# Where the SBUF tensors begin: small ones first, large ones at multiples of 512 bytes

## The chip, the cores and the metric

One Trainium2 chip, of whose eight NeuronCores the kernel uses one. The metric is the device time of one execution in microseconds (us). TensorE is PE in the profile (its weight loads are PEld), VectorE is DVE, ScalarE is ACT, GpSimd is POOL, SyncE is SP.

## The reference

The kernel computes three blocks in a row for a sequence of 256 tokens with 2048 features, in float32:

```python
for i in range(2):                                   # first_block
    h = pool_mixer(x, ...) if i == 0 else dilated_attention(x, ...)
    x = layer_norm(ALPHA * x + h, ln_mix_g[i], ln_mix_b[i])
    x = layer_norm(ALPHA * x + relu(x @ w_up[i])**2 @ w_down[i], ln_mlp_g[i], ln_mlp_b[i])
...                                                  # second_block, one layer
proj = rmsnorm(x) @ w_in                             # state-space input, q, kv, key with rotation
y = concat(rmsnorm(s5_group(u)), rmsnorm(mla_group(c_q, c_kv, k_pe)))
h = x + y @ w_out
h = h + (silu(conv(gate)) * conv(val)) @ w_down      # gate, val from rmsnorm(h) @ w_up
out = rmsnorm(h)
```

Nearly all the arithmetic is products of the 256 tokens with weight matrices that are each read once, some 590 MB in all. The hidden widths are 8192 in both mlp parts and 5632 (twice that for gate and value) in the last part.

## The kernel before

**Weights.** All matrices lie in HBM as one row of chunks of 128 partitions x 2048 float32 (1 MiB), in the order of use. SyncE loads chunk after chunk (`load`, L454) into one of four slots of `raw`. ScalarE copies the slot into `whi` with type fp32r, which is its high part (`hi1`, L544). VectorE subtracts, `wlo = raw - whi` (`lo1`, L1066), and thereby also frees the slot of `raw` for the next load. The activations are split in the same way (`xhi` and `xlo`, the halves of `x_pair`). A float32 product is then three fp32r matmuls.

**Products.** In the "up" direction (also for q, k, v and the projections) a tile of 128 x 128 weights is the stationary operand and 256 tokens of an activation are the moving one: `three`, L1879 to L1881, 256 columns each, called by `tile`, `quad_tile` and `pair_first`. In the "down" direction 128 tokens of the activation are stationary and a row of 512 weights moves: `rows_tile`, L1927 to L1929, 512 columns each. `project_kv` also has a form in which 128 columns of weights move (L2264 to L2266). Results go to PSUM; VectorE adds the down results to the residual `resid` (L1104).

**Order.** Each engine has its own hand-written program, and semaphores join them: a slot of `whi` and `wlo` is converted again when PE has used it (`chunk_used`), a slot of `raw` is loaded again when VectorE has made `wlo` (`lo_ready`). The stages are pooling mixer, mlp, attention, attention output, mlp, mixer (state space and latent attention), gated part with convolution. The loops run over groups of 512 hidden features, whose up product for the next group stands before the down product of this one.

**SBUF.** In each partition `raw`, `whi` and `wlo` take 32 KiB each and `resid` 16 KiB. Small tensors (features, constants, tables, statistics) take 18.1 KiB. Everything else lies in an arena: a base, and hand-given offsets in KiB from it (`at`), so that tensors with disjoint lifetimes share space. The lines of this are:

```python
        raw = sb("raw", [P, SLOTS, CW])
        whi = sb("whi", [P, SLOTS, CW], F32R)
...
        arena = (nc.sbuf_base + 31) // 32 * 32

        def at(name, kib, shape, dt=F32):
            return nc.alloc_sbuf_tensor_at(name, shape, dt, offset=arena + int(kib * 1024))
...
        win_a = at("win_a", 65, [P, 4, PAD + T])
        win_b = at("win_b", 69.25, [P, 4, PAD + T])
```

`sb` takes the next free bytes, from a multiple of 32 on. `nc.sbuf_base` is the first free byte; it is 1121 before the first tensor.

Of the kernel before, what the change touches and what calls it, by code (L numbers as in the profile page):

```python
# [14 lines left out]
F32R = mybir.dt.float32r  # L15
# [5 lines left out]
P = 128  # L21
T = 256
D = 2048
# [4 lines left out]
SLOTS = 4  # L28
CW = 2048
# [128 lines left out]
def build(nc, x_t, x_rows, gain_rows, weights, ssm_compact, ssm_skip, features, consts, dist_table, ssm_lam, positions, out):  # L158
    with ExitStack() as ctx:
# [3 lines left out]
        def sb(name, shape, dt=F32, scope=ctx):  # L163
            return scope.enter_context(nc.sbuf_tensor(name, shape, dt))


        raw = sb("raw", [P, SLOTS, CW])
        whi = sb("whi", [P, SLOTS, CW], F32R)
        wlo = sb("wlo", [P, SLOTS, CW], F32R)
        resid = sb("resid", [P, 2, D])  # L170
        feat = sb("feat", [P, N_FEAT])
        const = sb("const", [P, N_CONST])
        ones = sb("ones", [P, P])
# [19 lines left out]
        row_max = sb("row_max", [P, 2])  # L193
        row_den = sb("row_den", [P, 2])
        m_max, m_den = row_max, row_den


        arena = (nc.sbuf_base + 31) // 32 * 32
# [2349 lines left out]
```

## Time and profile before

| | |
|---|---|
| Time, median of 3 runs | 3390.26 us (3387.9 to 3401.41) |
| Span of the profiled execution, first to last instruction | 3391.1 us |
| PE busy | 3290.7 us, 97% |
| DVE, ACT, POOL busy | 1970.8 us (58%), 1458.4 us (43%), 337.2 us (10%) |
| Moved by DMA | 613.49 MB, mean 181 GB/s |
| Mean granted TensorE clock | 0.988 of full speed |

The profile is of one execution, which isn't one of the three timed ones; only its span is known. Busy PE means that a matmul was somewhere in the array: matmuls overlap, so the duration of one (284 ns for 256 columns) is longer than the distance from its start to the next start. The distance between starts has to be read from the timeline.

### The profile page before, as it was taken

To read this page: it belongs to the slowest core of one execution; us is meant where nothing else is said; L and a number is where in the kernel's file an instruction comes from. 1 tells how busy PE (TensorE), PEld (TensorE's weight loads), DVE (VectorE), ACT (ScalarE), POOL (GpSimd) and SP (SyncE) were. 2 spreads that over 40 slices of the span, in tenths; PEclk is the share of its full clock that TensorE was granted. 3 is DMA by queue.
4 is the path that set the end of the run, shared out by engine and by line. 5 is a ranking of instruction groups with operands and counts; after the bars stand their busy time and mean duration, and the time that the engine had idled before them with its cause. 6 is when DMAs were issued, how large, how long until landed. Compare 5 with 4: busy or idle time off the path is not lost.

```text
span 3391.1 us, 54551 instructions
## 1 busy us (share of the span) xinstructions
PE 3290.7 (97%) x22384; PEld 3042.5 (90%) x22384; DVE 1970.8 (58%) x1727; ACT 1458.4 (43%) x1287; POOL 337.2 (10%) x478
## 2 busy tenths in 40 slices
PE   7899999999999999999999999989999999999999
PEld 7888999999989999998999999979887999999997
DVE  7756555555565443556555555576756656665666
ACT  4335444444444433345444344435564544444443
POOL 1301323333230000000000000004200000000000
PEclk9999999999999999999999999999999999999999
DMA  6355555556544544445555555535334555555553
GB/s 261 141 181 206 199 195 198 203 195 204 194 165 180 182 154 151 168 180 224 186 186 186 186 186 186 186 124 217 124 132 149 199 186 186 186 186 186 184 187 112
DMA packets 117693, 613.49 MB, mean 181 GB/s; under 512 B 14480, under 2 KB 45264, under 8 KB 47184
## 3 DMA queue, kind: packets, MB, share of 16 engines
q1 hardware_dynamic: 94640, 594.79, 49.1%
q10 hardware_dynamic: 22944, 17.10, 1.5%
q8 instruction: 87, 1.43, 0.2%
q14 instruction: 22, 0.18, 0.0%
HBM read 599.26 MB, written 12.58 MB: 180 GB/s over the span
## 4 chain that ended last, share of the span: by engine, by line
PE 93%; DVE 4%; ACT 2%; issue 1%; DMA 1%; SPq 0%; POOL 0%; DVEq 0%; ACTq 0%; POOLq 0%
PE ps L1879 18%; PE ps L1881 18%; PE ps L1880 18%; PE ps L1927 12%; PE ps L1929 12%; PE ps L1928 12%; DVE wlo L1066 1%; DMA raw<-weights 1%; ACT whi L544 0%; PE ps L2006 0%; PE ps L2203 0%; DVE row_stats L1115 0%; PE ps L2117 0%; PE ps L2099 0%; PE ps L2106 0%
## 5 line engine op out<-in xcount | busy, mean ns | idle before, releaser
L1066 DVE TENSOR_TENSOR wlo<-raw,whi 128x2048 fp32r<-128x2048 f32 (+2 forms) x572 | 1255.5, 2201 | 1095.6 <-ACT whi L544 1094.4
L544 ACT ACTIVATE whi<-raw 128x2048 fp32r<-128x2048 f32 (+2 forms) x572 | 1044.0, 1832 | 1589.1 <-PE ps L1881 1010.0
L1879 PE MATMUL ps<-x_pair,whi 128*128 128x256 f32 x5104 | 1451.5, 284 | 44.1 <-DVE wlo L1066 26.7
L1880 PE MATMUL ps<-x_pair,whi 128*128 128x256 f32 x5104 | 1447.7, 284 | 4.0 <-issue 4.0
L1881 PE MATMUL ps<-x_pair,wlo 128*128 128x256 f32 x5104 | 1449.6, 284 | 0.0
L1879 PEld LDWEIGHTS ps<-x_pair,whi 128*128 128x128 f32 x5104 | 971.5, 190 | 48.5 <-issue 40.6
L1880 PEld LDWEIGHTS ps<-x_pair,whi 128*128 128x128 f32 x5104 | 970.4, 190 | 6.2 <-issue 4.4
L1881 PEld LDWEIGHTS ps<-x_pair,wlo 128*128 128x128 f32 x5104 | 970.0, 190 | 0.0
L1927 PE MATMUL ps<-whi,hid_hi 128*128 128x512 f32 x1280 | 506.3, 396 | 0.0
L1929 PE MATMUL ps<-whi,hid_lo 128*128 128x512 f32 x1280 | 505.0, 395 | 0.0
L1928 PE MATMUL ps<-wlo,hid_hi 128*128 128x512 f32 x1280 | 504.8, 394 | 0.0
L1104 DVE TENSOR_TENSOR resid<-resid,ps 128x1024 f32<-128x1024 f32 x167 | 203.8, 1220 | 192.6 <-PE ps L1929 189.9
L1929 PEld LDWEIGHTS ps<-whi,hid_lo 128*128 128x128 f32 x1280 | 241.0, 188 | 56.4
L1927 PEld LDWEIGHTS ps<-whi,hid_hi 128*128 128x128 f32 x1280 | 241.1, 188 | 54.7 <-DVE resid L1104 0.2
L1928 PEld LDWEIGHTS ps<-wlo,hid_hi 128*128 128x128 f32 x1280 | 241.2, 188 | 54.6
L391 POOL TENSOR_TENSOR scan_room<-state,hop 128x64 f32<-128x64 f32 (+3 forms) x20 | 9.8, 491 | 1336.3 <-ACT state L880 1334.9
L1713 DVE SCALAR_TENSOR_TENSOR conv<-ps,feat,conv 128x255 f32<-128x255 f32 (+1 forms) x176 | 72.5, 474 | 2.7
L1838 POOL TENSOR_TENSOR c_wide<-job_tmp 64x160 f32<-64x160 f32 x64 | 62.2, 972 | 4.9
L1849 POOL TENSOR_TENSOR inner_out<-inner_out,lag_out 128x256 f32<-128x256 f32 x16 | 11.8, 738 | 495.3 <-ACT lag_out L638 485.4
L1838 POOL TENSOR_TENSOR b_wide<-job_tmp 64x128 f32<-64x128 f32 x64 | 56.3, 879 | 4.9
L776 ACT ACTIVATE qkv_t<-ps 128x768 f32<-128x768 f32 x24 | 19.5, 812 | 76.7 <-PE ps L1881 76.7
L1841 POOL TENSOR_TENSOR b_four<-job_tmp 64x128 f32<-64x128 f32 x64 | 51.0, 797 | 0.0
(353 smaller groups left out, 2512.6 us busy)
## 6 DMA issues: line engine op xcount, KB each, us to landing
raw<-weights SPq DMA_DIRECT2D x539, 1024.0 KB, 4.8
read_tab<-read_tables SPq DMA_DIRECT2D x2, 3072.0 KB, 10.4
raw<-weights SPq DMA_DIRECT2D x8, 640.0 KB, 10.4
drive_tables<-drive_out ACTq DMA_DIRECT2D x16, 256.0 KB, 6.0
read_tables<-c_wide ACTq DMA_DIRECT2D x32, 128.0 KB, 5.9
drive_tab<-drive_tables SPq DMA_DIRECT2D x4, 1024.0 KB, 6.8
x_in<-x_t SPq DMA_DIRECT2D x4, 512.0 KB, 6.5
resid<-x_rows ACTq DMA_DIRECT2D x1, 2048.0 KB, 14.0
```

The costliest lines, as they stand in the source:

```text
L544: act.activation(whi[:, s, 0:width], raw[:, s, 0:width], ACT.Copy).then_inc(hi_ready, 1)
L1066: dve.tensor_tensor(wlo[:, s, 0:width], raw[:, s, 0:width], whi[:, s, 0:width].bitcast(F32), ALU.subtract).then_inc(lo_ready, 1)
L1104: return dve.tensor_tensor(r, r, ps[:, bank:bank + 2, :], ALU.add).then_inc(sem_, n)
L1713: ins = dve.scalar_tensor_tensor(out=o, in0=block_ps(half_)[:, nt, 0:T - lag], scalar=fcol("ffn_conv_w_2", i + tap * (2 * FF2 // P)), in1= ...
L1838: step(pool.tensor_tensor(wide[rows, e, :, :, 16 * g:16 * g + 16], a[rows], b[rows], ALU.add))
L1841: step(pool.tensor_tensor(b_four[rows, e, :, :, 16 * g:16 * g + 16], a[rows, :, STEP - 1:STEP, :].to_broadcast(same), b[rows, :, STEP - 1: ...
L1879: pe.matmul(o, w_hi, x_hi, start=first, stop=False)
L1880: pe.matmul(o, w_hi, x_lo, start=False, stop=False)
L1881: return pe.matmul(o, w_lo, x_hi, start=False, stop=last)
L1927: pe.matmul(o, xh[:, k, t], whi[:, s, c], start=first and j == 0, stop=False)
L1928: pe.matmul(o, xh[:, k, t], wlo[:, s, c], start=False, stop=False)
L1929: ins = pe.matmul(o, xl[:, k, t], whi[:, s, c], start=False, stop=last and j == 3)
```

## The change

The three weight buffers and the residual are allocated after the small tensors and not before them, and ahead of them stands a tensor `to_line`, just large enough that `raw` begins at a multiple of 512 bytes. The three buffers and `resid` are multiples of 512 bytes long, so each of them and the arena behind them begins at one too.

```diff
-        raw = sb("raw", [P, SLOTS, CW])
-        whi = sb("whi", [P, SLOTS, CW], F32R)
-        wlo = sb("wlo", [P, SLOTS, CW], F32R)
-        resid = sb("resid", [P, 2, D])
         feat = sb("feat", [P, N_FEAT])
         const = sb("const", [P, N_CONST])
...
         m_max, m_den = row_max, row_den
+
+        sb("to_line", [P, (-((nc.sbuf_base + 31) // 32 * 32) % 512) // 4])
+        raw = sb("raw", [P, SLOTS, CW])
+        whi = sb("whi", [P, SLOTS, CW], F32R)
+        wlo = sb("wlo", [P, SLOTS, CW], F32R)
+        resid = sb("resid", [P, 2, D])
 
 
         arena = (nc.sbuf_base + 31) // 32 * 32
```

No other line changes.

## Rows read from the trace of the kernel before

**Rows 1.** The page, parts 1 and 2: busy time; tenths in 40 slices.

```profile
PE 3290.7 (97%) x22384; PEld 3042.5 (90%) x22384; DVE 1970.8 (58%) x1727; ACT 1458.4 (43%) x1287; POOL 337.2 (10%) x478
...
PEclk9999999999999999999999999999999999999999
DMA  6355555556544544445555555535334555555553
```

**Rows 2.** The page, part 4: the chain that ended last, by engine and line.

```profile
PE 93%; DVE 4%; ACT 2%; issue 1%; DMA 1%; SPq 0%; POOL 0%; DVEq 0%; ACTq 0%; POOLq 0%
PE ps L1879 18%; PE ps L1881 18%; PE ps L1880 18%; PE ps L1927 12%; PE ps L1929 12%; PE ps L1928 12%; DVE wlo L1066 1%; DMA raw<-weights 1%; ACT whi L544 0%; PE ps L2006 0%; PE ps L2203 0%; DVE row_stats L1115 0%; PE ps L2117 0%; PE ps L2099 0%; PE ps L2106 0%
```

**Rows 3.** The waits: who waited for whom, total us, times, longest us.

```profile
ACT whi L544 <- PE ps L1881: 1010.0, 281, 15.2
...
PE ps L1879 <- DVE wlo L1066: 33.1, 7, 17.0
...
ACT whi L544 <- DMA raw<-weights: 12.8, 5, 4.3
```

**Rows 4.** Instructions of lines L736 and L1372: duration ns min/median/max.

```profile
L736 ACT ACTIVATE pool_hi<-win_b x2: 1042/1051/1060, 80.8 to 139.5; 128x1024 fp32r<-128x1024 f32 x2
L736 ACT ACTIVATE pool_hi<-win_a x2: 1040/1050/1059, 103.5 to 151.1; 128x1024 fp32r<-128x1024 f32 x2
...
L1372 DVE SCALAR_TENSOR_TENSOR win_b<-win_b,u_pad x2: 1215/1217/1219, 79.6 to 133.3; 128x1024 f32<-128x1024 f32 x2
L1372 DVE SCALAR_TENSOR_TENSOR win_a<-win_a,u_pad x2: 1217/1220/1224, 102.2 to 145.5; 128x1024 f32<-128x1024 f32 x2
```

**Rows 5.** The chain from 0 (start, us, what); GB/s in 40 slices of 0:60.

```profile
5.05 20.48 DMA raw<-weights
...
GB/s 0 83 338 342 358 423 422 437 421 437 431 415 431 426 431 407 418 407 447 388 429 408 418 429 200 11 0 0 87 393 393 382 257 388 393 410 109 0 0 11
```

**Rows 6.** Windows: us, busy (count) by engine, PEclk, DMA share, GB/s.

```profile
1016.00:1017.50 1.50, 1.50 (x9) 1.50 (x8) 1.50 (x2) 1.50 (x4) 0.00 (x0) 0.50 1.01 426
```

**Rows 7.** Timeline of PE (start us, us long): at half clock, then full clock.

```profile
1016.02 0.41 PE L1880 MATMUL ps<-x_pair,whi 128*128 128x256 f32 x1
...
1017.52 0.41 PE L1881 MATMUL ps<-x_pair,wlo 128*128 128x256 f32 x1
...
1199.73 0.28 PE L1879 MATMUL ps<-x_pair,whi 128*128 128x256 f32 x1
...
1211.97 0.28 PE L1879 MATMUL ps<-x_pair,whi 128*128 128x256 f32 x1
```

**Rows 8.** Timeline in the last stage; windows of up blocks in two successive groups.

```profile
2959.93 0.28 PE L1879 MATMUL ps<-x_pair,whi 128*128 128x256 f32 x1
...
2965.98 0.28 PE L1879 MATMUL ps<-x_pair,whi 128*128 128x256 f32 x1
...
2951.50:2995.50 44.00, 44.00 (x373) 44.00 (x372) 24.84 (x19) 19.17 (x14) 0.00 (x0) 1.00 0.52 189
3019.50:3063.50 44.00, 44.00 (x369) 44.00 (x368) 24.52 (x19) 19.09 (x14) 0.00 (x0) 1.00 0.53 189
```

**Rows 9.** Timeline of PE in a down product of the first mlp.

```profile
500.69 0.39 PE L1927 MATMUL ps<-whi,hid_hi 128*128 128x512 f32 x1
...
511.85 0.40 PE L1927 MATMUL ps<-whi,hid_hi 128*128 128x512 f32 x1
```

**Rows 10.** Groups by line and form: busy us, mean ns of one, idle before.

```profile
L1879 PE MATMUL ps<-x_pair,whi 128*128 128x256 f32 x5104 | 1451.5, 284 | 44.1 <-DVE wlo L1066 26.7 <-issue 12.4 <-DVE x_pair L1157 3.2
...
L1927 PE MATMUL ps<-whi,hid_hi 128*128 128x512 f32 x1280 | 506.3, 396 | 0.0
...
L1927 PE MATMUL ps<-whi,end_hi 128*128 128x512 f32 x32 | 12.6, 395 | 0.0
```

**Rows 11.** Timeline of PE in `project_kv`, 128 moving columns.

```profile
2433.34 0.28 PE L2265 MATMUL ps<-wlo,ckv_hi 128*128 128x128 f32 x1
...
2434.46 0.27 PE L2266 MATMUL ps<-whi,ckv_lo 128*128 128x128 f32 x1
```

## The prediction

> **What bounds the kernel now.** I read the page's first two parts first: TensorE (PE) is busy 97% of the span and its granted clock is at the top digit in all forty slices, while VectorE, ScalarE and the DMA engines stand at 58%, 43% and about half [rows 1]. Then the chain that ended last: 93% of it is PE, and nearly all of that is six lines, the three matmuls of `three()` (L1879 to L1881, 256 columns each) and the three of `rows_tile()` (L1927 to L1929, 512 columns each). DVE has 4%, ScalarE 2%, DMA 1% [rows 2]. The waits say which way the coupling runs: ScalarE's conversion of weights (L544) waits 1010.0 us for L1881 on PE to let go of a buffer and only 12.8 us for weights to land; PE waits 33.1 us in all for VectorE's low part (L1066) [rows 3]. So the only price that can move this kernel by per cents is the spacing of successive matmuls, and the only place where a transfer is the limit is the start.
>
> **What the change does, worked out from the allocator.** In this program the allocator begins to hand out SBUF at byte 1121 of each partition, and it rounds each tensor up to 32 bytes. Before, `raw` begins at 1152, `whi` at 33920, `wlo` at 66688, `resid` at 99456: each 128 bytes past a multiple of 512. The small tensors follow and end at 134376, so the arena begins at 134400, which is 256 past a multiple of 512. After, the small tensors occupy 1152 to 19688, `to_line` takes the 256 bytes from 19712, and `raw`, `whi`, `wlo`, `resid` and the arena begin at 19968, 52736, 85504, 118272 and 134656: all multiples of 512. Offsets in the arena are all multiples of 256 bytes and nearly all of 512, so their residues move with the base. The small tensors keep their residues exactly, because they again begin at 1152. No instruction, wait, transfer or queue order is added, removed or moved; `to_line` is never read or written. The sum therefore has only prices per access, engine by engine.
>
> **VectorE and ScalarE.** The trace of before has one direct comparison. `win_a` begins at arena + 65 KiB, 256 past a line of 512 bytes, and `win_b` at arena + 69.25 KiB, on one. ScalarE's copy of 1024 elements takes 1040 to 1059 ns from the one and 1042 to 1060 ns from the other [rows 4]. VectorE's pooling step (L1372), with the same operand read and written in place, takes 1217 to 1224 ns on the one and 1215 to 1219 ns on the other [rows 4]. So these starts cost neither engine more than some 5 ns in an operation of 1 us, and which of the two is quicker is within the spread. I take zero for both. If it were not zero it would still lie beside PE, since L544 waits for PE [rows 3]; without that cover the 539 full conversions at L544 at 5 ns each would be 3 us.
>
> **DMA.** In steady state a shorter landing only lengthens a wait for PE. On the path it counts in the first 25 us: the chain holds one DMA piece of 20.48 us from 5.05 us on, while the engines move 407 to 447 GB/s in almost every slice [rows 5]. These transfers already run at that rate with destinations 128 bytes off a line. The bounds: no less than zero gained, and at most one part in 33 of the 20.48 us, 0.6 us; I take zero. The Trainium skill, page "DMA: Bandwidth & Descriptors", section "How a descriptor splits into AXI transactions", says that a descriptor of 256-byte-aligned start is cut into 256-byte transactions and that an unaligned start costs an extra, partly wasted one; stated for reads, it would make 33 of 32 for a row of 8192 bytes that begins 128 bytes off, if it held for the writing side too. By that rule the sum would be 0.6 us lower; by the rate in the rows it stays. Either way it is below what a measurement tells.
>
> **TensorE, the term that matters.** Spacing is taken from matmul starts. At a granted clock of 0.50 the 256-column matmuls start every 213 ns (1016.02 to 1017.52, seven steps) [rows 6, 7], one column per 0.833 ns, so at full clock 256 columns are 106.7 ns and 512 are 213.3 ns of pure streaming. At full clock the trace shows, for 256 columns, 120.0 ns (1199.73 to 1211.97, 102 steps) in one place and 118.6 ns (2959.93 to 2965.98, 51 steps) in another [rows 7, 8]; for 512 columns 232.5 ns (500.69 to 511.85, 48 steps) [rows 9]. So each 256-column matmul carries 12 to 13.3 ns above its columns, each 512-column one 19 ns. Is any of it the start address? There are 15,936 matmuls of 256 columns in the split arithmetic (3 x 5104, and 624 in the smaller groups of the same lines, which read pool_hi, cq_hi, ckv_hi and gelu_hi) and 5,088 of 512 (3 x 1280, and 1,248 in smaller groups, the least of which is that of end_hi) [rows 10]. The whole excess is 15,936 x 12.6 + 5,088 x 19 = 298 us. That is the outer bound of any gain.
>
> Two things in the trace speak for an excess that has nothing to do with addresses. First, in the last stage, where the same code reads the same four slots and the same `x_pair` every time, the block of 372 up matmuls alternates: a window of 44 us holds 373 of them, in the next group 369, and so on in turn over six groups [rows 8]. Two levels from one set of addresses: the level is set by something else. Second, the 128-column matmuls of `project_kv`, whose streaming would take only 53 ns, start every 112 ns (2433.34 to 2434.46, ten steps) [rows 11], so the load of the stationary 128 columns sets a floor of about 111 ns beside which the 256-column matmul has little room: 120 is that floor plus a hand-over. What the trace lacks is a long run of matmuls whose operands begin on a line of 512 bytes, so the address part isn't excluded. The Trainium skill, page "SBUF — State Buffer", section "Specifications (TRN2)", speaks against the change: it gives cachelines of 16 bytes, and every start of before is a multiple of 16 already. By that rule the term is zero; by the reckoning with lines of 512 bytes under the rivals it would be -110 us. I take zero.
>
> **The sum.** Span before 3391.1 us, itself 0.8 us above the median 3390.3 of the runs shown; changes 0 + 0 + 0 + 0. Forecast 3390.3 us. What moves it without any cause in the layout is the pair of levels. Read over all up blocks from 23.8 to 3336.4 us, some 14,100 matmuls, about 60% lie at 118.6 and 40% at 120.0. All at the lower level would give 0.4 x 15,936 x 1.4 ns = 9 us less, 3381; all at the upper one 0.6 x 15,936 x 1.4 ns = 13 us more, 3404. The 3 runs shown spread from 3387.9 to 3401.4, about this size.
>
> **Rivals.** (a) *Lines of 512 bytes cost the array's reads.* A tile of `whi` is 512 bytes per partition; at residue 128 it touches two lines, after the change one. A moving tile of 1024 bytes at residue 256 touches three, then two; a moving row of 2048 bytes of `whi` touches five, then four. If the excess were made of lines, with m per moving and s per stationary line, 3m + 2s = 13.3 and 5m + 2s = 19.0 give m = 2.85 and s = 2.4 ns. The change takes one of each from each matmul, 5.2 ns x 21,024 = 110 us: 3280 us. All of it would show, because ScalarE, VectorE and the DMA have room. For it: the two equations have sensible roots. Against: the two levels at one set of addresses, and the 111 ns floor of a load that the line can't have made alone. Chance 0.06, with 0.01 more for a smaller gain of over 0.5% from any placement.
> (b) *Both of the array's reads now fall in step* (the slower side). Before, `x_pair` lies 100,480 bytes above `whi`, 128 bytes out of phase with it modulo 512; after, 81,920, exactly in phase, and so for `wlo` and for the hidden tiles. If stationary and moving reads that begin in the same phase get in each other's way, each pair pays a further step. The only step in spacing that this trace shows at full clock is 1.4 ns; 15,936 x 1.4 = 22 us: 3412 us. It passes 0.5% (17 us) once 76% of the up matmuls pay it. For it: PE is on the chain everywhere, so any such price adds up. Against: nothing in the trace shows the two reads in each other's way; where the stationary load is the limit and a moving read runs beside each one, the spacing is an even 112 ns [rows 11]. Chance 0.06, with 0.01 more for a fall of most blocks into the upper level together with a late start.
> (c) *The change doesn't do what it says*, for instance if the pad is rounded otherwise and the bases miss the line. The same 3390 us, as no access is dearer; it is part of "same". Chance 0.03.
>
> **How the numbers follow.** No effect, with (c): 0.86, and it gives 3378 to 3404: the lower end is 9 us of levels, 0.6 us of DMA and the 2.4 us by which the fastest run lies under the median, the upper end the 13 us of levels. The rest, 0.14, lies outside on both sides, so the range stays there. A measurement of this kernel can tell about 0.5% (17 us) from no change. Faster by over that: 0.07. Slower: 0.07. Within: 0.86.
>
> **What would show it.** In the profile of the changed kernel the spacing of 256-column matmuls should again be 118.6 or 120.0 ns and of 512-column ones 232.5; L544, L1066, L1104 the same to a few ns; the first weight piece again some 20 us; PE's share of the chain again 93%. Right for the wrong reason would be a shorter excess made up elsewhere. Rival (a) shows as spacings of about 115 and 227 ns in every block from the first on, (b) as 121 ns or more everywhere, and a change of the 111 ns floor in `project_kv` would say that the stationary load is what feels the address. If all of the difference is in how many blocks stand at 120.0, it is the levels and not the layout.

## The result, and the profile after

| | before | after |
|---|---|---|
| Time, median | 3391.7 us (6 runs, 3387.9 to 3401.4) | 3379.6 us (6 runs, 3378.6 to 3380.0) |
| Ratio to before | | 0.9955, 95% interval 0.9940 to 0.9970 |
| Span of the profiled execution | 3391.1 us | 3378.0 us |
| PE busy | 3290.7 us | 3278.7 us |

The kernel became faster by 0.45%, which is less than the 0.5% within which I had called it "same", but clear of the interval. The forecast of no effect was wrong.

The page of the changed kernel, parts 1 and 2, and the chain by engine (all line numbers are higher by two: `three` is L1881 to L1883, `rows_tile` L1929 to L1931):

```profile
PE 3278.7 (97%) x22384; PEld 3054.8 (90%) x22384; DVE 1970.7 (58%) x1727; ACT 1457.7 (43%) x1287; POOL 352.2 (10%) x478
...
PEclk9999999999999999999999999999999999999999
...
PE 92%; DVE 5%; ACT 2%; issue 1%; DMA 1%; SPq 0%; POOL 0%; DVEq 0%; ACTq 0%; POOLq 0%
```

These answer to [rows 1, 2]: PE is busy 12 us less, VectorE and ScalarE are busy as before. GpSimd (POOL) is busy 15 us more, 352.2 against 337.2. It has 0% of the chain in both kernels, so this costs nothing here; no run looks for its cause. In the same way the lines for L736 (now L738) and the first weight piece (start us, us long) answer to [rows 4, 5]:

```profile
L738 ACT ACTIVATE pool_hi<-win_b x2: 1042/1051/1060, 80.8 to 140.9; 128x1024 fp32r<-128x1024 f32 x2
L738 ACT ACTIVATE pool_hi<-win_a x2: 1040/1049/1058, 104.5 to 152.5; 128x1024 fp32r<-128x1024 f32 x2
```

```profile
5.09 20.41 DMA raw<-weights
```

ScalarE is unchanged, and the DMA piece takes 20.41 us where it took 20.48. So the difference is in the spacing of matmuls. The timeline of PE in the changed kernel (start us, us long), first an up product, then a down product, the same places as [rows 7, 9]:

```profile
1202.80 0.28 PE L1882 MATMUL ps<-x_pair,whi 128*128 128x256 f32 x1
...
1208.92 0.28 PE L1882 MATMUL ps<-x_pair,whi 128*128 128x256 f32 x1
```

```profile
500.21 0.39 PE L1929 MATMUL ps<-whi,hid_hi 128*128 128x512 f32 x1
...
511.77 0.39 PE L1929 MATMUL ps<-whi,hid_hi 128*128 128x512 f32 x1
```

The first pair is 51 steps of 120.0 ns. The second is 51 steps of 226.7 ns, where [rows 9] have 232.5. And the weight loads of the up product have become longer. The groups by line and form (busy us, mean ns of one, idle before), one of the kernel before, then two of the changed kernel:

```profile
L1880 PEld LDWEIGHTS ps<-x_pair,whi 128*128 128x128 f32 x5104 | 970.4, 190 | 6.2 <-issue 4.4
...
L1882 PEld LDWEIGHTS ps<-x_pair,whi 128*128 128x128 f32 x5104 | 988.8, 194 | 6.0 <-issue 4.4
...
L1930 PEld LDWEIGHTS ps<-wlo,hid_hi 128*128 128x128 f32 x1280 | 240.5, 188 | 48.5
```

Before, they were at 190 in the up product and 188 in the down product. So there are two effects of opposite sign. To have one number for each, I took, in one profiled execution of every layout of this study, all unbroken stretches of 24 matmuls of one form that read the weights, and averaged their spacing over the whole profile (some 550 such stretches for 256 columns, some 155 for 512; stretches at the lower clock are left out). Before: 119.4 and 232.4 ns. After: 120.1 and 226.9 ns. With the counts of the prediction, 5,088 x 5.5 ns = 28 us are gained and 15,936 x 0.75 ns (the difference before rounding) = 12 us are lost, 16 us in sum; the spans differ by 13.1 us.

### The profile page after: what moved, and what is told of

Same layout as the page of the kernel before. It is cut to its first block, busy times and chain, and to the rows that moved or that the text cites. A ratio compares the mean times of both kernels' runs of the same rounds, so it can differ in the third digit from the quotient of the medians.

```text
span 3378.0 us, 54551 instructions
## 1 busy us (share of the span) xinstructions
PE 3278.7 (97%) x22384; PEld 3054.8 (90%) x22384; DVE 1970.7 (58%) x1727; ACT 1457.7 (43%) x1287; POOL 352.2 (10%) x478
## 4 chain that ended last, share of the span: by engine, by line
PE 92%; DVE 5%; ACT 2%; issue 1%; DMA 1%; SPq 0%; POOL 0%; DVEq 0%; ACTq 0%; POOLq 0%
PE ps L1881 18%; PE ps L1882 18%; PE ps L1883 18%; PE ps L1929 11%; PE ps L1930 11%; PE ps L1931 11%; DVE wlo L1068 1%; ACT whi L546 1%; DMA raw<-weights 1%; PE ps L2008 0%; PE ps L2205 0%; DVE row_stats L1117 0%; PE ps L2119 0%; PE ps L2101 0%; DVE resid L1111 0%
## 5 line engine op out<-in xcount | busy, mean ns | idle before, releaser
L1881 PE MATMUL ps<-x_pair,whi 128*128 128x256 f32 x5104 | 1457.2, 285 | 42.9 <-DVE wlo L1068 25.9
L1883 PE MATMUL ps<-x_pair,wlo 128*128 128x256 f32 x5104 | 1452.5, 285 | 0.0
L1881 PEld LDWEIGHTS ps<-x_pair,whi 128*128 128x128 f32 x5104 | 988.4, 194 | 47.1 <-issue 40.5
L1882 PEld LDWEIGHTS ps<-x_pair,whi 128*128 128x128 f32 x5104 | 988.8, 194 | 6.0 <-issue 4.4
L1883 PEld LDWEIGHTS ps<-x_pair,wlo 128*128 128x128 f32 x5104 | 988.6, 194 | 0.0
L1929 PE MATMUL ps<-whi,hid_hi 128*128 128x512 f32 x1280 | 499.7, 390 | 0.2 <-DVE resid L1106 0.2
L1931 PE MATMUL ps<-whi,hid_lo 128*128 128x512 f32 x1280 | 498.1, 389 | 0.0
L1931 PEld LDWEIGHTS ps<-whi,hid_lo 128*128 128x128 f32 x1280 | 240.3, 188 | 50.1
L1929 PEld LDWEIGHTS ps<-whi,hid_hi 128*128 128x128 f32 x1280 | 240.4, 188 | 49.4 <-DVE resid L1106 0.6
L1840 POOL TENSOR_TENSOR c_wide<-job_tmp 64x160 f32<-64x160 f32 x64 | 71.2, 1112 | 4.9
L1929 PE MATMUL ps<-whi,x_pair 128*128 128x512 f32 x128 | 49.8, 389 | 0.0
```

What stands on the lines that cost most here:

```text
L1840: step(pool.tensor_tensor(wide[rows, e, :, :, 16 * g:16 * g + 16], a[rows], b[rows], ALU.add))
L1881: pe.matmul(o, w_hi, x_hi, start=first, stop=False)
L1882: pe.matmul(o, w_hi, x_lo, start=False, stop=False)
L1883: return pe.matmul(o, w_lo, x_hi, start=False, stop=last)
L1929: pe.matmul(o, xh[:, k, t], whi[:, s, c], start=first and j == 0, stop=False)
L1931: ins = pe.matmul(o, xl[:, k, t], whi[:, s, c], start=False, stop=last and j == 3)
```

## The experiments

The question was which property of the addresses does it. In the labels, w is the number of bytes by which the weight buffers and the residual begin past a multiple of 512, a the same for the arena. Before is w 128, a 256; the change is w 0, a 0. From the fifth run on I use the *phase*: start of the activation tensor less start of `whi`, modulo 256 bytes. Of before it is 128, of the change 0. Each ratio is to runs of the kernel before on the same chip. Their medians were 3398.8 us for the first four layouts, 3394.3 for `up128_rest0`, `up0_rest128`, `apart64` and `apart32`, 3396.2 for `apart224`, `up160_rest192`, `up32_rest0` and `up96_rest0`, and 3397.9 for the last, `wlo_32_up`.

### Which buffer: one half of the change at a time

`w0_a256`, on the changed kernel (its pad before the weights is written in the same form, with 0), and `w128_a0`, on the kernel before:

```diff
         resid = sb("resid", [P, 2, D])
...
+        n_pad = ((256 - (nc.sbuf_base + 31) // 32 * 32) % 512) // 4
+        if n_pad:
+            sb("to_arena", [P, n_pad])
```

```diff
         m_max, m_den = row_max, row_den
...
+        n_pad = ((0 - (nc.sbuf_base + 31) // 32 * 32) % 512) // 4
+        if n_pad:
+            sb("to_arena", [P, n_pad])
```

> Weight buffers and residual on a line of 512 bytes as in the change, arena 256 bytes off it as before. Measured so far: 512-column matmuls start every 232.4 ns before and 226.9 after, 256-column ones every 119.4 (mean of two levels) before and 120.1 after. Theory W (the start of the weight buffers alone decides both): 226.9 and 120.1, 3380 us. Theory A (the start of the arena alone decides): 232.4 and 119.4, 3392 us. Theory P (only the phase between the two, modulo 512, decides): they are out of phase, so 232.4 and 119.4, 3392 us. Theory L (each operand that begins on a line of 512 bytes counts for itself): 512 columns about 229 to 230.

Measured: 120.1 and 226.9 ns; 3379.4 us, ratio 0.9947 (0.9933 to 0.9960).

> The other half: weight buffers and residual stay where they were before (128 bytes off a line of 512), the arena alone is put on a line. Theory W: 232.4 and 119.4 ns, 3392 us. Theory A: 226.9 and 120.1 ns, 3380 us. Theory P: out of phase, 232.4 and 119.4, 3392 us. Theory L: about 229 to 230 for 512 columns.

Measured: 119.4 and 232.8 ns; 3395.2 us, ratio 0.9994 (0.9983 to 1.0006).

The arena's place on a line of 512 bytes does nothing by itself, and the weights' place does everything. After these two, theory W stands and A, P modulo 512 and L have fallen.

### Line or phase: both off the line, but in step

`w256_a256` is `w0_a256` with 256 for the pad before the weights too; `w128_a128` is the kernel before with 128 for the arena's pad, so its weight buffers lie where they always did.

> Both weight buffers and arena begin 256 bytes past a line of 512: in phase with each other, but off the line. Theory P (phase between the two): as after the change, 226.9 and 120.1 ns, 3380 us. Theories W and A with a line of 512 bytes: no gain, 232.4 and 119.4 ns, 3392 us. If multiples of 256 are enough, W gives the times of the change as well, which the next run then tells from P.

Measured: 120.1 and 226.9 ns; 3378.4 us, ratio 0.9946 (0.9932 to 0.9959).

> Both begin 128 bytes past a line of 512: in phase, and neither on a multiple of 256. The weight buffers lie exactly where they did before. Theory P: 226.9 and 120.1 ns, 3380 us. Theories W, A and L, with a line of 512 or of 256 bytes: 232.4 and 119.4 ns, 3392 us.

Measured: 120.1 and 226.9 ns; 3378.8 us, ratio 0.9945 (0.9931 to 0.9959).

The second fells theory W: the weights are 128 bytes off every line of 256 or 512, no allocation stands before them that didn't stand there before, and the whole gain is there. The order of tensors in SBUF and the line of 512 bytes are no part of the cause. What the four quick layouts (0,0), (0,256), (256,256) and (128,128) have in common, against the two slow ones (128,256) and (128,0), is a distance between arena and weights that is a multiple of 256 bytes; the slow ones are 128 off one. So it is P, with 256 in place of 512. The granted clock doesn't make the gain: at a mean of 0.987 the kernel before took 3396.3 us (median of 10 executions, on several chips), the change 3379.8 (median of 5).

### One tensor alone: each form by its own phase

`x_pair` is the moving operand of nearly all 256-column matmuls; `hid`, which stays, is the stationary one of most 512-column matmuls. In 384 of these, in the first stage, `x_pair` itself is the stationary operand, of the same lines. `up128_rest0` is `w0_a256` with the line below (in front of the arena 256 bytes are free), `up0_rest128` is `w128_a0` with the same:

```diff
-        x_pair = at("x_pair", 0, [P, 2, DT, T], F32R)
+        x_pair = at("x_pair", -0.125, [P, 2, DT, T], F32R)
```

> Call the distance between the start of an activation tensor and the start of whi, modulo 256 bytes, their phase. The runs so far: phase 128 (before; arena on a line with weights 128 off) gives 232.4 to 232.8 ns per 512-column matmul and a mean of 119.4 per 256-column one; phase 0 (four layouts) gives 226.9 and 120.1. Here x_pair, the moving operand of nearly all 256-column matmuls, is moved down by 128 bytes and everything else of the arena stays at phase 0. Theory P256 (the phase of the two operands of one matmul decides, each form for itself): 226.9 for 512 columns with hid and 118.6 to 120.0, mean 119.4, for 256 columns; 15,936 x 0.75 ns = 12 us quicker than the change, 3367 us. Theory G (only the arena's base or the layout as a whole decides, not the pair of operands): 226.9 and 120.1, 3379 us.

Measured: 119.7 and 227.5 ns; 3378.5 us, ratio 0.9949 (0.9936 to 0.9962). The 512-column matmuls that read `hid` kept 226.5 to 229, and 256 columns left the constant 120.0: again some blocks at 118.5 to 119 and others at 120.0. But more blocks stand at the upper level than before, and of the 12 us expected nothing measurable came. The granted clock may hide a part: it was 0.985 to 0.987 here and 0.987 to 0.989 in the layouts with phase 0. Within this one kernel the 512-column matmuls that read `x_pair` start every 232.4 ns, those that read `hid` every 227.0.

> The mirror image: weights where they were before, arena base at phase 128, x_pair moved down by 128 bytes to phase 0. Theory P256: 120.1 ns for 256 columns and 232.4 for the 512-column matmuls with hid; 12 us slower than before, about 3405 us where before reads 3392. Theory G: as before, 232.4 and 119.4.

Measured: 120.1 and 231.8 ns; 3408.9 us, ratio 1.0038 (1.0025 to 1.0051): slower than before, as expected, and the 231.8 is a mixture. The timeline of PE in this run, an up and a down product:

```profile
1205.74 0.28 PE L1882 MATMUL ps<-x_pair,whi 128*128 128x256 f32 x1
...
1206.46 0.28 PE L1882 MATMUL ps<-x_pair,whi 128*128 128x256 f32 x1
```

```profile
599.83 0.40 PE L1930 MATMUL ps<-whi,hid_hi 128*128 128x512 f32 x1
...
605.40 0.39 PE L1930 MATMUL ps<-whi,hid_hi 128*128 128x512 f32 x1
```

Six steps of 120.0 ns, 24 steps of 232.1 ns: the up product of the change and the down product of before, in one kernel. The exception is the 384 down matmuls that read `x_pair`: they start every 226.8 ns, those with `hid` every 232.3, though lines and weight buffers are the same and the two groups are within 0.3 ns of each other in the kernel before and in the changed one. So moving one tensor by 128 bytes changes the matmuls that read it and leaves the others where they were, and theory G falls. The loss of 0.38% is the up half of the change almost without its down half.

### Other phases

The kernel before with the arena's pad set so that its phase is 64, 32 and 224 (`apart64`, `apart32`, `apart224`: 192, 160 and 352 in place of the 0 above).

> Weights where they were before, whole arena at a distance of 64 bytes modulo 256 from them. If the price of being out of phase is all or nothing, 232.4 and 119.4 ns, 3392 us; if it grows with the distance from the nearest multiple of 256, about 229.7 and 119.8, 3386 us; if only a distance of 128 costs, 226.9 and 120.1, 3380 us.

Measured: 118.1 and 233.5 ns; 3379.4 us, ratio 0.9948 (0.9933 to 0.9963). None of the three: the 512-column spacing is the highest so far, the 256-column one the lowest. That the time is that of the third guess is chance.

> As the run at 64 bytes, with a distance of 32 bytes modulo 256. All or nothing: 232.4 and 119.4 ns, 3392 us. Growing with the distance: about 228.3 and 120.0, 3383 us. Only 128 costs: 226.9 and 120.1, 3380 us.

Measured: 116.8 and 233.4 ns; 3369.3 us, ratio 0.9919 (0.9903 to 0.9935). Missed too, and the most useful run of the study: 256-column matmuls are at their best at a phase at which 512-column ones are at their worst.

> The whole arena 32 bytes short of a multiple of 256 from the weights, the mirror image of the run at 32. If only the size of the distance counts: 116.8 and 233.4 ns, 3369 us. If its sign counts, that is which operand's read is ahead: 256-column matmuls at 119 ns or more; and 512-column ones, whose operands have changed places, may then be the quicker ones.

Measured: 118.7 and 233.5 ns; 3387.0 us, ratio 0.9978 (0.9969 to 0.9988). For 256 columns the sign counts (118.7 at 32 bytes short, 116.8 at 32 bytes past), though the level is a little lower than I had set for that case; for 512 columns it doesn't.

`up160_rest192` has the arena at phase 192 (320 in place of the 0) and `x_pair` at -0.03125 KiB, 32 bytes lower:

> x_pair at phase 160 (-96), the rest at 192 (-64). If only the size of the distance counts: 256 columns about 118.7 as at 96, 512 columns 233.5 as at 64, about 3389 us. If the sign counts: 256 columns at 119.4 or more, and 512 columns between 227 and 232.

Measured: 118.5 and 229.4 ns; 3369.1 us, ratio 0.9926 (0.9905 to 0.9946). For 512 columns the sign does count here: 228.9 at 192 once the matmuls that read `x_pair` are taken out, 233.5 at 64. For 256 columns 118.5 is what the size of the distance alone was to give, but only because I had guessed 118.7 for a phase of 96, which the next section measures at 120.2.

This run holds more than it was made for. 469 of its 256-column matmuls don't move `x_pair` but `pool_hi`, `cq_hi`, `gelu_hi` or their low parts, which lie at phase 192. They start every 115.3 ns on average, the lowest mean of any phase, in two levels of about 113.5 and 117.8. One of the low stretches in the timeline of PE:

```profile
144.05 0.28 PE L1882 MATMUL ps<-pool_hi,whi 128*128 128x256 f32 x1
...
147.45 0.28 PE L1882 MATMUL ps<-pool_hi,whi 128*128 128x256 f32 x1
```

These are 30 steps of 113.3 ns. The same matmuls take 119.7 ns in the changed kernel and 117.0 in `apart32`.

### The two best phases together

Of the whole layouts measured so far, 32 is the best phase for 256 columns and 0 the best for 512. `up32_rest0` is `w0_a256` with `x_pair` at -0.21875 KiB (phase 32), `up96_rest0` with -0.15625 KiB (phase 96).

> x_pair at phase 32 to the weights, everything else of the arena at phase 0. Measured: the whole arena at phase 32 gave 116.8 ns per 256-column matmul and 233.4 per 512-column one (3369.3 us); the whole at phase 0 gave 120.1 and 226.9 (3379.5 us). Theory P256 (the phase of each matmul's own two operands): 116.8 and 226.9 together; against the whole at 32 that is 6.5 ns x 4,704 matmuls (those of 512 columns that don't read x_pair) = 30 us less, 3339 us. Theory G (the arena's base or the layout as a whole): 120.1 and 226.9, 3379 us. Theory B (the end is bound by ScalarE or VectorE once PE is quicker): the spacings of P256 within blocks, but more waits for wlo and a span above 3355 us.

Measured: 116.8 and 227.5 ns (226.9 where `hid` is read); 3333.0 us, ratio 0.9822 (0.9805 to 0.9840). This beats both kernels: 1.8% less than before, four times the gain of the change. Theory P256 gave 3339 us. The chain by engine and the timeline of PE in this run, an up product, a down product with `hid` and one with `x_pair`:

```profile
PE 92%; DVE 5%; ACT 2%; issue 1%; DMA 1%; SPq 0%; POOL 0%; DVEq 0%; ACTq 0%; POOLq 0%
```

```profile
1199.85 0.28 PE L1886 MATMUL ps<-x_pair,whi 128*128 128x256 f32 x1
...
1205.79 0.28 PE L1886 MATMUL ps<-x_pair,whi 128*128 128x256 f32 x1
```

```profile
499.79 0.39 PE L1934 MATMUL ps<-whi,hid_hi 128*128 128x512 f32 x1
...
511.35 0.39 PE L1934 MATMUL ps<-whi,hid_hi 128*128 128x512 f32 x1
```

```profile
200.33 0.40 PE L1936 MATMUL ps<-whi,x_pair 128*128 128x512 f32 x1
...
208.73 0.40 PE L1936 MATMUL ps<-whi,x_pair 128*128 128x512 f32 x1
```

```profile
PE ps L1886 <- DVE wlo L1073: 35.0, 8, 17.3
```

The steps are 51 of 116.5 ns, 51 of 226.7 and 36 of 233.3. So the same tensor at phase 32 is good as a moving operand and bad as a stationary one, in one kernel. The 256-column matmuls that don't read `x_pair`, and so stay at phase 0, are at 119.7 beside its 116.7. PE still has 92% of the chain, and L1886 waits for `wlo` 35.0 us in all, where [rows 3] have 33.1: theory B falls, VectorE and ScalarE follow.

> x_pair at phase 96, the rest at 0. Between the measured 118.1 ns at 64 and 119.4 at 128, if the spacing of 256-column matmuls rises evenly from its low at 32: about 118.7, and 226.9 for 512 columns with hid; 3379.5 - 15,936 x 1.4 ns + 384 x 6 ns = 3359 us. If only the phases 32 and 64 are good: 120.1, 3380 us.

Measured: 120.2 and 227.7 ns; 3383.5 us, ratio 0.9966 (0.9953 to 0.9979). The even rise from 32 on is refuted: 116.8, 118.1, 120.2, 119.4 at 32, 64, 96, 128.

### Own operands, or the next load beside them

One question was left: in `up32_rest0`, `wlo` gets 32 bytes ahead of it (`sb("gap", [P, 8])` before its allocation), so that the three matmuls of a tile no longer have one phase. `resid`, which stands behind it, moves by 32 bytes too.

> As the best layout so far (x_pair at phase 32 to whi, the rest of the arena at phase 0; 116.8 and 226.9 ns), but wlo begins 32 bytes later, so x_pair is at phase 0 to wlo. In the up product the order is whi with xhi, whi with xlo, wlo with xhi. Theory O (a matmul is paced by the phase of its own stationary and moving operand): the stretch that begins with the third (wlo) is the long one, about 120, the other two 116.8; mean 117.9. Theory N (a matmul is paced by its moving read against the load of the next stationary tile, which runs beside it): the stretch that begins with the second (xlo streams, wlo is loaded) is the long one. In the down product the second matmul moves wlo, now at phase 224 to hid: 233.4 against 226.9 for the other two, mean 229.1, under either theory. Sum over the best layout: 15,936 x 1.1 + 5,088 x 2.2 ns = 29 us, 3362 us.

Measured: 117.5 and 232.5 ns; 3373.5 us, ratio 0.9929 (0.9913 to 0.9946). By line, mean distance to the next start: 117.1, 117.4 and 117.5 ns for the three of the up product; 232.4, 234.4 and 230.5 ns for the three of the down product. In `up32_rest0` they are even: 116.7 for each of the three, and 226.9, 226.9, 226.8 with `hid`. Neither theory fits. The up product shows no one long stretch, and in the down product all three lines are slow, though two of them have both operands at phase 0. So in this one run the distance between the two weight buffers matters too, and whatever is disturbed is not confined to one matmul. The mechanism is open: the runs show on which distances the spacing depends, not what happens in the chip.

The table of all phases (mean spacing in ns; in brackets the layouts, or the tensor where only a part of a layout has this phase):

| phase | 256 columns, activation moves | 512 columns, weights move |
|---|---|---|
| 0 | 120.1 (five layouts) | 226.9 (four layouts, and `hid` in three more) |
| 32 | 116.8 (two) | 233.4 |
| 64 | 118.1 | 233.5 |
| 96 | 120.2 | 234.3 (`x_pair` in `up96_rest0`, 384 matmuls) |
| 128 | 119.4, 119.4, 119.7 | 232.4, 232.8, 232.3 |
| 160 | 118.5 | 233.3 (`x_pair` in `up160_rest192`, 384 matmuls) |
| 192 | 115.3 (all but `x_pair` in `up160_rest192`, 469 matmuls) | 228.9 |
| 224 | 118.7 | 233.5 |

The values of parts are means over single steps at full clock, without steps over 30% longer than usual; where both can be had they lie up to 0.4 ns below those of the stretches. `x_pair` at phase 192 with the rest at 0 is the layout that the table suggests next; it wasn't run.

## Why the prediction was wrong, point by point

- **What bounds the kernel** was right, and so was the consequence that only the spacing of matmuls could matter. The time differences of the study go with it but for some us, in which the granted clock has a part.
- **VectorE, ScalarE, DMA at zero** was right: 1042 to 1060 ns again at L738, and 20.41 us for the first weight piece against 20.48. The rule of the Trainium skill about unaligned starts of transfers ("DMA: Bandwidth & Descriptors", "How a descriptor splits into AXI transactions") would have made 0.6 us of it; the difference of 0.07 us shows nothing of the kind for the writing side. GpSimd had no term in the sum; it was busy 15 us more, off the chain.
- **"I take zero" for the start address on TensorE is the step that failed.** It has a price of both signs: -5.5 ns per 512-column matmul and +0.75 ns per 256-column one, so that of 28 us gained 16 are left over in sum. The rule of the Trainium skill that the prediction took as speaking for zero ("SBUF — State Buffer", "Specifications (TRN2)", lines of 16 bytes) doesn't decide it: all starts of this study are multiples of 32 bytes, and the spacing differs by up to 3%. The two things that I read as evidence didn't bear it either. The floor of some 111 ns is indeed unmoved by the layout, as the lines below show (the place of [rows 11] in the changed kernel, ten steps of 111 ns). But it belongs to 128-column matmuls. That 120 is this floor plus a hand-over doesn't stand, since the 256-column ones were seen at 116.7 and at 113.3. And that blocks at one set of addresses had two levels excluded only that the address sets everything: with phase 0 the two levels are gone (120.0 in nearly every stretch), and with phase 32 there is one level at 116.7. So which levels there are depends on the phase, and I had them down as noise against it. What switches between two levels at phase 128 is open.

```profile
2436.17 0.27 PE L2267 MATMUL ps<-wlo,ckv_hi 128*128 128x128 f32 x1
...
2437.28 0.27 PE L2268 MATMUL ps<-whi,ckv_lo 128*128 128x128 f32 x1
```

- I had also said that the trace of before holds no long run of operands on a line of 512 bytes, and then put 86% on zero. With a term of unknown size on the one engine that bounds the kernel, and 298 us between its ends, that was too much.
- **Rival (a), lines of 512 bytes:** its 5.2 ns per matmul is close to the 5.5 ns measured at 512 columns, but by chance. `w128_a128` has no tile on a line and the full gain, and the 256-column matmuls of the change lost time where (a) gave them 5.2 ns.
- **Rival (b), both reads in step:** for the 256-column matmuls it had the direction: in step, nearly all of them are at 120 ns. But the price was half of what I took (0.75 ns over the mean of before instead of 1.4 ns), being in step isn't what singles them out (phase 96 gives 120.2 too), and in the down product being in step is the gain.
- **Rival (c), that the change doesn't do what it says:** the changed spacings exclude it.
- **The range** 3378 to 3404 held 3379.6 by luck: I had reached its lower end by blocks falling to the lower level, and what happened is that all went to the upper one and the down product paid for it.
- **That ScalarE and VectorE have room** (under rival (a)) holds as far as it was tried: with 1.8% less time, PE still has 92% of the chain.

That the sums of spacings give the spans only roughly also has to be said: 16 us against 13 for the change, and for `up32_rest0` against before 15,936 x 2.6 + 5,088 x 4.9 ns = 66 us against 60. For the change the traces show most of the gap. 230 of the 256-column matmuls of its profile ran at a granted clock of 0.50, and 183 in that of before; each of these 47 takes some 91 ns more than at full clock, 4 us in all. For `up32_rest0` the stretches overstate the gain: over all single steps at full clock the 256-column spacing falls by 2.4 ns and not by 2.6, which gives 63 us.

## What to carry to other kernels

When float32-wide (fp32r) matmuls stream back to back and PE is the bound, the distance in bytes between the stationary and the moving tensor is worth trying as a tuning knob. In this kernel it was worth up to 3% per form, and the best value differed with the form. So measure it per form and place each activation tensor by its own phase to the weights. Keep several weight buffers in step with each other until you have measured otherwise: the one run that broke this took the 512-column spacing from 226.9 to 232.5 ns. Aligning everything to a round number finds one point of this, not the best one. An excess over the ideal spacing that takes two levels without a reason in the code is worth a layout experiment, which costs one pad of a few bytes.

## What the runs showed of the hardware that I had not expected

- The spacing of 512-column fp32r matmuls goes from 226.9 to 233.5 ns (2.9%) and that of 256-column ones from 116.8 to 120.2 ns (2.9%) with the distance between two tensors modulo 256 bytes; a part of a run at phase 192 goes down to 113.3. The absolute starts make no difference: four layouts with the same distance and different starts agree within 0.1 ns. The 128-column matmuls of `project_kv` stay at some 111 ns at phases 0, 32 and 128.
- The Trainium skill, page "SBUF — State Buffer", section "Who interferes with whom", gives PE two independent read ports and says that PE never waits on anyone. Nothing here speaks against other engines leaving PE alone. But the spacing of PE's matmuls depends on the distance between the two tensors that it reads (226.9 against 233.4 ns for 512 columns), so by these runs its two reads are not independent of each other's addresses. How they meet is not shown.
- Layouts with phase 0 also time more evenly: 5 or 6 runs of each of the four lie within 4.4 us, 15 runs of the kernel before on the same chip as three of them between 3390.3 and 3405.0 us. The record has a companion of this spread: executions of the kernel before at a mean granted clock of 0.985 took 3398.2 us (median of 12), those at 0.990 took 3389.1 (median of 3), and those of the phase-0 layouts all had 0.987 to 0.989. Whether the layout has a part in the granted clock, or the changing levels in the spread, no run tests.
